# Output projection of a transformer block: full-precision matmuls replaced by three split passes

**Profile.** The page is one execution under the profiler, slowest core; times in us unless marked ns, Lnnn a source line. Parts: engine busy times, 40 slices in busy tenths (PEclk is TensorE's granted clock), DMA queues, the critical chain, the costliest instruction groups (busy, mean ns, idle before and its releaser), DMA issues. The chain is left out here.

```text
span 2005.2 us, 27529 instructions
## 1 busy us (share of the span) xinstructions
PE 1812.3 (90%) x9432; PEld 1481.6 (74%) x9432; DVE 1224.4 (61%) x1999; ACT 1025.7 (51%) x1400; POOL 292.4 (15%) x506
## 2 busy tenths in 40 slices
PE   5899999999999999899997997399999999999970
PEld 2588998989898989788885444277787777787750
DVE  2444544436544646467775223668888888888856
ACT  2444554446644656323221222167777777777744
POOL 0200000001110111100000011111222222221104
PEclk9899999989999889899998998599999999999995
DMA  7351102100100100676554411389999999999947
GB/s 255 53 200 43 59 27 53 33 22 12 33 12 1 33 12 1 181 197 168 157 158 164 154 63 42 111 300 385 397 398 399 394 384 384 399 398 400 391 158 252
DMA packets 239033, 365.04 MB, mean 182 GB/s; under 512 B 27331, under 2 KB 125643, under 8 KB 238932
## 3 DMA queue, kind: packets, MB, share of 16 engines
q1 hardware_dynamic: 225778, 315.52, 45.8%
q0 software_dynamic: 7200, 26.22, 3.5%
q10 hardware_dynamic: 5956, 22.03, 2.7%
HBM read 325.97 MB, written 37.78 MB: 181 GB/s over the span
## 5 line engine op out<-in xcount | busy, mean ns | idle before, releaser
L2278 DVE TENSOR_TENSOR w_lo<-room,w_hi 128x2048 fp32r<-128x2048 f32 x102 | 233.1, 2286 | 40.9 <-ACT w_hi L2176 40.9
L785 PE MATMUL at_O<-at_v,at_PT 128*128 128x64 f32 x1632 | 212.5, 277 | 0.2 <-ACT at_PT L880 0.2
L2176 ACT ACTIVATE w_hi<-room 128x2048 fp32r<-128x2048 f32 x102 | 194.6, 1912 | 30.2 <-DMA room<-in_w_exp_down_dram 27.1
L785 PEld LDWEIGHTS at_O<-at_v,at_PT 128*128 128x128 f32 x1632 | 206.9, 200 | 0.6 <-ACT at_PT L880 0.5
L2278 DVE TENSOR_TENSOR w_lo<-wup,w_hi 128x2048 fp32r<-128x2048 f32 x68 | 155.7, 2293 | 61.0 <-ACT w_hi L2176 61.0
L2176 ACT ACTIVATE w_hi<-wup 128x2048 fp32r<-128x2048 f32 x68 | 130.2, 1917 | 110.4 <-DMA wup<-in_w_exp_up_dram 89.0
L880 ACT ACTIVATE at_PT<-at_T 128x512 f32<-128x512 f32 (+3 forms) x230 | 111.1, 497 | 146.7 <-PE at_T L760 145.2
L1089 DVE CUSTOM_DVE_ANT_0 at_X<-at_S,room 128x128 f32<-128x128 f32 (+5 forms) x192 | 138.7, 723 | 45.3 <-PE at_S L751 43.8
L935 ACT ACTIVATE at_X<-at_X,at_low 128x128 f32<-128x128 f32 (+5 forms) x192 | 143.1, 745 | 13.3 <-DVE at_low L1089 12.1
L670 PE MATMUL at_S<-h_hi,mix_hi 128*128 128x512 f32 x352 | 139.6, 396 | 0.0
L760 PE MATMUL at_T<-ident,at_X 128*128 128x128 f32 x848 | 131.3, 279 | 6.7 <-DVE at_v L1035 2.9
(11 more groups left out here) (328 smaller groups left out, 3999.0 us busy)
## 6 DMA issues: line engine op xcount, KB each, us to landing
wup<-in_w_exp_up_dram SPq DMA_DIRECT2D x34, 2048.0 KB, 10.7
room<-in_w_exp_down_dram SPq DMA_DIRECT2D x34, 2048.0 KB, 11.3
wgate<-in_w_exp_gate_dram SPq DMA_DIRECT2D x17, 2048.0 KB, 11.9
room<-in_w_exp_gate_dram SPq DMA_DIRECT2D x17, 2048.0 KB, 11.6
mix_raw<-in_w_in_dram SPq DMA_DIRECT2D x48, 512.0 KB, 5.2
expert_rows<-mod_ffn ACTq DMA_DIRECT2D x34, 512.0 KB, 6.3
mg_wada<-in_w_ada_dram SPq DMA_DIRECT2D x32, 512.0 KB, 4.0
wada<-in_w_ada_dram SPq DMA_DIRECT2D x4, 2048.0 KB, 22.9
```

The lines of the kernel that those rows point to most:

```text
L785: last = pe.matmul(out[:, 0:HD], a.PT[n % 2][:, off:off + P], v[:, 2 * ((u.k0 + off) // P) + b, :], start=(off == 0), stop=(off + P >= u.nk))
L2176: act.activation(w_hi[n][:, part], raw[:, part], ACT.Copy).then_inc(hi_done, 1)
L2278: dve.tensor_tensor(w_lo[n][:, part], raw[:, part], w_hi[n][:, part].bitcast(F32), ALU.subtract).then_inc(lo_done, 1)
```

**Old kernel.**

| what | value |
|---|---|
| median of three runs | 2007.26 us (2002.63 to 2009.82) |
| profiled execution | 2006.95 us, its span 2005.2 us |
| TensorE busy over the span | 1812.3 us (90%) |
| VectorE, ScalarE busy over the span | 1224.4 us (61%), 1025.7 us (51%) |
| mean granted TensorE clock | 0.949 of full speed |
| `project_out` in the span | 1087.8 us (first DMA issued) to 1257.5 us |
| its matmuls (L1583) | 115.0 us busy, 256 records |
| `w_out` (4096 KB) | lands 13.1 us after its issue at 1087.82 us |
| `route` until expert 0 starts | 1257.5 us to 1292.4 us |

**Task.**

```python
mixed = (g_merge_a * (y_a @ w_o_nsa[l]) + g_merge_b * (y_b @ w_o_fox[l])) @ w_out[l]   # (1024 x 1024) @ (1024 x 1024)
x = x + gt_m * rmsnorm(mixed, g_post_mix[l])
h2 = rmsnorm(x, g_pre_ffn[l]) * (1 + sc_f) + sh_f
y = hierarchical_moe(h2, w_router_group[l], b_router_group[l], w_router_expert[l], b_router_expert[l],
                     w_exp_gate[l], w_exp_up[l], w_exp_down[l])          # 32 experts
```

**Change tried.**

`w_out` is now loaded in two halves of 2048 KB into the memory of `x1` (which is free until the first tile is finished). ScalarE rounds it to `w_hi`, block by block, and VectorE subtracts to get `w_lo`; TensorE waits for all 8 blocks. For each tile ScalarE rounds the merged values to `mt`, and VectorE subtracts to get `mt_lo`, in front of its other work on the tile before. The projection issues three fp32r matmuls where one float32 matmul was. The scratch tile `junk` becomes `gain[0]`, so ScalarE waits until the gains have been folded in before it starts on the tiles. Expert 0's gate and up weights are loaded at the start of `route` instead of during `project_out`. In `finish`, what is left out is as in the loop before.

```diff
-def project_out(nc, g, d, mixT, mod, wr, br, out_loaded, x1, logits, h2_dram, expert_weights):
...
-        w = sb("w_out_sb", [P, ND, D])
-        w_loaded = sem("o_w_loaded")
+        w_raw, w_hi = x1, sb("w_out_hi", [P, ND, D], F32R)
+        w_lo = [sb(f"w_out_lo{n}", [P, ND, 512], F32R) for n in range(2)]
+        w_loaded = [sem(f"o_w_loaded{n}") for n in range(2)]
+        w_hi_done, w_lo_done, mt_hi_done = (sem(f"o_{n}") for n in ("w_hi_done", "w_lo_done", "mt_hi_done"))
         gain = [sb(f"gain{n}", [P, D]) for n in range(3)]
-        mt = [sb(f"mt{s}", [P, ND, P]) for s in range(2)]
+        mt, mt_lo = ([sb(f"mt_{n}{s}", [P, ND, P], F32R) for s in range(2)] for n in ("hi", "lo"))
         x = [sb(f"xo{s}", [P, D]) for s in range(2)]
...
-        junk = sb("ojunk", [P, D])
+        junk = gain[0]
...
-            sp.dma_start(w[:, :, :], d["w_out"][0].rearrange("(k p) n -> p k n", p=P)).then_inc(w_loaded, 16)
+            for n in range(2):
+                part = slice(n * ND // 2, (n + 1) * ND // 2)
+                sp.dma_start(w_raw[:, part, :], d["w_out"][0].rearrange("(k p) n -> p k n", p=P)[:, part, :]
+                             ).then_inc(w_loaded[n], 16)
             for n, gd in enumerate((d["g_post_mix"], d["g_pre_ffn"], d["g_post_ffn"])):
                 sp.dma_start(gain[n][:, :], gd[0:1, :].to_broadcast([P, D])).then_inc(gains, 16)
...
-            expert_weights.load_gate(sp, d, 0, 0)
-            expert_weights.load_up(sp, d, 0)
             over_tiles(sp, load, store)
...
                 for half in range(2):
                     cols = slice(half * 512, (half + 1) * 512)
                     for k in range(ND):
-                        last = pe.matmul(M[s][:, cols], mt[s][:, k, :], w[:, k, cols], start=(k == 0), stop=(k == ND - 1))
+                        pe.matmul(M[s][:, cols], mt[s][:, k, :], w_hi[:, k, cols], start=(k == 0), stop=False)
+                        pe.matmul(M[s][:, cols], mt[s][:, k, :], w_lo[half][:, k, :], start=False, stop=False)
+                        last = pe.matmul(M[s][:, cols], mt_lo[s][:, k, :], w_hi[:, k, cols], start=False, stop=(k == ND - 1))
                 last.then_inc(mixed, 1)
...
-            pe.wait_ge(w_loaded, 16)
+            pe.wait_ge(w_lo_done, ND)
             project(0, 0, 0)
...
             def stage(i, s, r):
                 act.wait_ge(mixed, i + 1)
-                act.activation(mt[s][:, :, :], mixT[:, :, bass.ds(i * P, P)], ACT.Copy).then_inc(staged, 1)
+                act.activation(mt[s][:, :, :], mixT[:, :, bass.ds(i * P, P)], ACT.Copy).then_inc(mt_hi_done, 1)
...
+            for k in range(ND):
+                if k % (ND // 2) == 0:
+                    act.wait_ge(w_loaded[k // (ND // 2)], 16)
+                act.activation(w_hi[:, k, :], w_raw[:, k, :], ACT.Copy).then_inc(w_hi_done, 1)
             act.sem_inc(mixed, 2)
+            act.wait_ge(added, 2 + 4 * D // 512 + 3)
             over_tiles(act, stage, norms)
...
             dve.wait_ge(added, 2 + 4 * D // 512)
+            for k in range(ND):
+                dve.wait_ge(w_hi_done, k + 1)
+                for half in range(2):
+                    cols = slice(half * 512, (half + 1) * 512)
+                    last = dve.tensor_tensor(w_lo[half][:, k, :], w_raw[:, k, cols], w_hi[:, k, cols].bitcast(F32),
+                                             ALU.subtract)
+                last.then_inc(w_lo_done, 1)
             dve.wait_ge(gains, 48)
...
             dve.wait_ge(added, 2 + 4 * D // 512 + 3)
             dve.wait_ge(out_loaded, 64)
-            with dve.Fori(0, NT // 2) as r:
-                for s in range(2):
...
+
+            def low_part(i, s, r):
+                dve.wait_ge(mt_hi_done, i + 1)
+                dve.tensor_tensor(mt_lo[s][:, :, :], mixT[:, :, bass.ds(i * P, P)], mt[s][:, :, :].bitcast(F32),
+                                  ALU.subtract).then_inc(staged, 1)
+
+            def finish(i, s, r):
+                x1_i = x1[:, bass.ds(i, 1), :].rearrange("p a n -> p (a n)")
+                chain = Chain(dve, dstep, i * D_STEPS + CREDIT)
+                dve.wait_ge(astep, i * A_STEPS + 2)
+                chain.link(dve.reciprocal(rstd[s][:, 0:1], ms[s][:, 0:1]))
...
+                dve.tensor_copy(h2T[:, 4:8, :], TP[:, 512:D].rearrange("p (k t) -> p k t", t=P)).then_inc(out_d, 1)
+                dve.wait_ge(routed, i + 2)
+                dve.tensor_tensor(logits[:, bass.ds(i, 1), :], LG[:, :].unsqueeze(1), br[:, :].unsqueeze(1), ALU.add
+                                  ).then_inc(logit, 1)
+
+            over_tiles(dve, low_part, finish)
...
         @block.sync
         def _(sp):
+            expert_weights.load_gate(sp, d, 0, 0)
+            expert_weights.load_up(sp, d, 0)
             expert_weights.load_down(sp, d, 0)
             expert_weights.load_gate(sp, d, 1, 1)
...
-        expert_weights = ExpertWeights(sb, sem, room)
...
         late.close()
+        expert_weights = ExpertWeights(sb, sem, room)
         route(nc, g, d, expert_weights, logits, rows, weights, ids, overflow)
```

More of the change, by code:

```diff
@@ L1518, in _, with project_out @@
                                    ALU.add).then_inc(mixed, 1)
-def project_out(nc, g, d, mixT, mod, wr, br, out_loaded, x1, logits, h2_dram, expert_weights):
+def project_out(nc, g, d, mixT, mod, wr, br, out_loaded, x1, logits, h2_dram):
     GT_M, SH_F, SC_F, GT_F = (slice(i * D, (i + 1) * D) for i in range(4))
@@ new lines, in low_part @@
+            def low_part(i, s, r):
[7 more added lines that the diff above has]
+                chain.link(dve.reciprocal(rstd[s][:, 0:1], ms[s][:, 0:1]))
+                chain.link(dve.scalar_tensor_tensor(out=scaled[s][:, :], in0=M[s][:, :], scalar=rstd[s][:, 0:1],
+                                                    in1=mod[:, GT_M], op0=ALU.mult, op1=ALU.mult))
+                dve.wait_ge(x_loaded[s], r * 16 + 16)
+                chain.link(dve.tensor_tensor(x1_i, scaled[s][:, :], x[s][:, :], ALU.add))
+                dve.wait_ge(astep, i * A_STEPS + 4)
+                chain.link(dve.reciprocal(rstd[s][:, 1:2], ms[s][:, 1:2]))
+                dve.wait_ge(stored[s], r * 16 + 16)
+                chain.link(dve.scalar_tensor_tensor(out=h2[s][:, :], in0=x1_i, scalar=rstd[s][:, 1:2],
+                                                    in1=mod[:, SC_F], op0=ALU.mult, op1=ALU.mult))
+                dve.wait_ge(turned, i + 1)
+                dve.wait_ge(routed, i + 1)
+                dve.tensor_copy(h2T[:, 4:8, :], TP[:, 512:D].rearrange("p (k t) -> p k t", t=P)).then_inc(out_d, 1)
+                dve.wait_ge(routed, i + 2)
+                dve.tensor_tensor(logits[:, bass.ds(i, 1), :], LG[:, :].unsqueeze(1), br[:, :].unsqueeze(1), ALU.add
+                                  ).then_inc(logit, 1)
@@ L2469, in decoder_block @@
         overflow = sb("overflow", [P, 2 + N_OVF], I32)
-        project_out(nc, g, d, mixT, mod, w_router, b_router, out_loaded, x1, logits, h2_dram, expert_weights)
+        project_out(nc, g, d, mixT, mod, w_router, b_router, out_loaded, x1, logits, h2_dram)
         late.close()
+        expert_weights = ExpertWeights(sb, sem, room)
         route(nc, g, d, expert_weights, logits, rows, weights, ids, overflow)
```

**After the run.** The kernel now needs 0.85% more time.

The changed kernel took 2027.84 us (median of 13 runs, 2014.33 to 2031.63) against 2009.1 us for the kernel before (13 runs): a ratio of 1.0085, 95% interval 1.0068 to 1.0103. By the ratio it is slower by 17 us; the two medians are 18.7 us apart. The forecast had been 2012 us.

A forecast was written before the change was run, and what follows sets the result against it. TensorE was taken to set the pace in the output projection. Start +15, clock +1, norms +1, two tiles −5.8 and six tiles −6 gave +5 us: 2012 us, range 2002 to 2020.

The forecast's parts named there:

- TensorE's saving at the upper clock: Output projection: 16 products per tile fall from about 13.8 to 10.9 us, 2.9 us less, 23 us in all.
- The late start: Start of output projection: remainders, gains, staging and subtraction put the first matmul near 1116, 15 us later.
- The wait in each tile: Output projection: VectorE makes tile i+2's remainder after tile i's logits; the waiting projection gives back 1.9 of 2.9 us.
- the 6 us that six tiles were to save: Output projection: six tiles keep what the wait leaves of their 2.9 us saving, −6 us in the sum.
- the other way out: Output projection: a clock that stays low through tile 0 and dips later gives about 2020 us.
- The loads of expert 0: Routing stage: loading expert 0's weights there should be hidden behind its 34 us.

**Why the prediction was wrong.**

**The main cause.** The changed kernel is 17 us slower for two reasons, and 15.8 us of that can be read off the output projection stage. Its first projection starts 14.1 us later than before. And each of the last six of the eight tiles, which had been expected to become about 1 us shorter, became 1 us longer (19.0 instead of 17.95 us), because TensorE waits in front of every projection for VectorE's subtraction that makes `mt_lo`, and with that wait its granted clock falls to the low level each time. With TensorE kept at work in that wait by seven additional matmuls whose result nobody uses, the six projections took 66.0 us instead of 79.8, the stage 174.0 us instead of 185.5, and the kernel 2013.6 us instead of 2027.8. In that run the stage was 4.3 us longer than before. So the clock costs the stage 11.5 us net, which is nearly all of the difference between the 5 us that were forecast and the 17 that came.

**TensorE's saving at the upper clock: right.** The forecast said that a projection falls from 13.8 to 10.9 us, as a float32 matmul takes two passes of 0.44 us and its three replacements 0.68 us together. The passes were 0.43 us and 0.227 us apart, and at the upper clock, which TensorE had there only with the wait filled or all but gone, a projection took 10.9 to 11.1 us.

**The late start: right.** The forecast named the chain: the 16 subtractions for the remainder of the weights, the gains, the rounding, and the subtraction for tile 0. It was priced at 15 us and measured 14.1, with 9.7 us left when tile 0's transposes start (11.2 by the forecast: 15, 1 for the clock and 1 for the norms, less 5.8 for two projections). It is on the path: with the weights' remainder left out and the wait for the gains taken away, the first projection started 7.4 us earlier, the stage ended 7.5 us earlier (177.95 instead of 185.5 us) and the kernel took 2015.6 us.

**The wait in each tile: its length right, its effect on the clock not seen.** The forecast said that the remainder (`mt_lo`) for the tile after next stands behind the logits in VectorE's order and makes the projection wait, giving back 1.9 of 2.9 us. TensorE does wait 1.6 to 2.1 us there, and what lies between the six projections takes 11.2 us more than before (34.3 instead of 23.1 us), where six times 1.9 are 11.4.

**The step that failed: the 6 us that six tiles were to save.** The forecast gave each of them 1 us (2.9 less 1.9). For that it took each projection at the upper clock and allowed for a fall only ahead of the first tile, where it put it at 1 us. In the changed kernel TensorE is idle for 0.9 us ahead of the router's matmuls, as before, and now for 1.6 to 2.1 us behind them. Each projection has 8 to 14 passes at 0.43 us, the pace of 1.2 GHz, before it goes on at 0.227 us, the pace of 2.4 GHz. Mean granted clocks of 0.78 to 0.87 in the six projections stand against 1.00 in five of six before. So the six projections became 4.8 us shorter (79.8 instead of 84.6 us), where the forecast had taken 17.4 us off them; that and the wait's 11.2 us make the tiles 6.3 us longer instead of 6 us shorter. A clock that stays low through tile 0 and dips later had been named as the other way out, with about 2020 us; that was the right mechanism, at too small a size. The Trainium skill, TensorE: Matmul & The Clock Gate, describes a like case, in bf16 and with PSUM banks taken in turn, under "A second HAM failure mode: psum-queue depth-cycling" (HAM is its name for what sets TensorE's clock): short and frequent idle spells of TensorE between groups of matmuls make its clock go back and forth between the two levels. This case's traces agree, with idle spells of 0.9 and 1.6 to 2.1 us in each tile of 19 us and the granted clock between 0.50 and 1.00.

**It is the idleness, not the kind of pass.** The kernel before, with its float32 matmuls and a wait of 1.6 to 1.7 us put in front of each of the six projections, had clocks of 0.82 to 0.90 in them and went from 2008 to 2035.5 us. In the changed kernel with VectorE's remainder moved ahead of the logits (2010.7 us), the two kinds of tile alternated for a while: 11.0 us at clock 1.00 behind a wait of 0.38 us, 13.6 us at 0.80 behind one of 1.74 us.

**The loads of expert 0: right.** Moved alone, in the kernel before, they changed nothing beyond the scatter of 0.2% (2009.2 us, ratio 1.0002, interval 0.9982 to 1.0023). The routing stage takes 34.8 us in the changed kernel, with the loads at its start, and in the kernel before, without them.

**What stays open.** Behind 1.6 us or more of idleness the clock fell at every projection, 20 in all: at all six in the changed kernel, in the kernel before with the wait and in the kernel with the shorter start, and at the two that still had such a wait with the remainder moved up. But it can fall without such a wait. With the remainder moved up it fell at two of the four behind 0.4 us or less. It fell at one of six in the kernel before and at two of six with only the loads of expert 0 moved, each time behind a wait of about 0.4 us. With the wait filled, it fell at two of six while the added matmuls ran. What share the short transposes and the router's matmuls of 36 columns ahead of the wait have in it, no run here separates. The last 1 to 3 us of the 17 lie within the scatter of the other stages.

**What to carry to other kernels.**

Price a new wait of TensorE twice: by its length, and by the matmuls behind it at half pace, wherever TensorE's clock stood at its upper level before. Here a wait of 1.6 to 2.1 us cost about 1.9 us of clock in each tile on top (11.5 us in six). A preparation that feeds TensorE belongs, in the preparing engine's program order, ahead of everything that waits for TensorE itself; and a one-off split of weights ahead of the first tile has to be paid back by the tiles that follow, which eight tiles at 2.9 us less can do only if little else is taken from them.

**What the runs showed of the hardware that had not been expected.**

- Seven useless matmuls in each of six tiles (42 of them) made the changed kernel 14 us faster (2013.6 against 2027.8 us): TensorE's granted clock stayed at 1.00 in four of the tiles, and in the other two it was the useless matmuls that ran at the low level (0.50 and 0.53) and not the projection.
- Passes of 512 columns started 0.43 us apart at the low level of the clock and 0.227 us apart at the upper one. In two of the changed kernel's six waits the granted clock was still 1.00 to the end and fell only after TensorE was at work again: a clock read during the wait alone would have missed it.
- A table load of ScalarE, 1.28 us ahead of the rounding in two of the last six tiles, cost little in the changed kernel's order (TensorE waited 2.05 and 2.07 us in these two tiles, 1.63 to 1.74 us in the others) and became the limit once the remainder had been moved ahead of the logits (1.74 us against 0.23 to 0.39). The Trainium skill, ScalarE: Activation LUTs, section "What ACT_TABLE_LOAD costs", has about 1283 ns for the load itself, which the trace confirms (1.28 us), and about 1380 ns for a drain with it; that is not seen here: the load starts 0.01 us after ScalarE's instruction before it has ended (1164.77 + 0.60, then 1165.38), and the next rounding 0.01 us after the load's end (1165.38 + 1.28, then 1166.67).
